# Feed-forward products turned round: 128 tokens as weights of TensorE, rows of 512 columns, the last 32 tokens in plain float32

### What is the reference?

```python
u = rms_norm(h, norm2_g[l])
gate, up = jnp.split(u @ w_gate_up[l], 2, axis=-1)
h = h + (jax.nn.silu(gate) * up) @ w_down[l]
```

### What does the change do?

In the feed-forward, the tokens become the stationary operand and the weights the moving one. Two units (a pair) now hold 512 columns by 512 rows of the weights, fetched in rows of 2 KB. For the first 128 of the 160 tokens a pair takes 12 matmuls of 512 columns on the rounded parts; for the last 32 tokens, 16 matmuls of 128 columns on the float32 weights as they landed, each quarter of the columns into its own 32 output rows. The plain ones come first in a step, and their own count (plain_used) joins the low part in freeing the landing place. Results have tokens in rows: VectorE and ScalarE handle 512 columns at a time, and TensorE turns them back by transposes, once per 16 units in gate and up (11 times) and once per 22 in down (4 times). The down stage has 88 units, none of them half as wide. The diff, cut to its core:

```diff
 DOWN_U = 6
-STAGES = [("qkv", 48), ("z", 54), ("out", 32), ("gu", 176), ("down", 96), ("in2", 52), ("out2", 32), ("wq", 32)]
+PAIRS, PAIR_U, BLOCK_U = 11, 16, 22
+STAGES = [("qkv", 48), ("z", 54), ("out", 32), ("gu", 176), ("down", 88), ("in2", 52), ("out2", 32), ("wq", 32)]
...
+            def row_source(g, name, j):
+                if name == "w_gu":
+                    n, half, s = j // PAIR_U, j // UKT % 2, j % UKT
+                    first, apart = 2 * UKT * n + 2 * half, 4
+                else:
+                    first, apart, s = 4 * DOWN_U * (j // BLOCK_U), DOWN_U, j % BLOCK_U
+                first += s // 4 + s % 2 * 2 * apart
+                k = 4 * (s // 2 % 2)
+                return A[name][first:first + apart + 1:apart, :, k * P:(k + 4) * P].rearrange("i p c -> p i c")
...
-                sp.dma_start(raw_of(g)[:, 0:width], A[name][j, :, 0:width]).then_inc(arrival_sem(g), 16)
+                        if before >= G0:
+                            sp.wait_ge(plain_used, before + 1 - G0)
+                source = row_source(g, name, j) if G0 <= g < B2 else A[name][j]
+                place = tiled(raw_of(g)) if G0 <= g < B2 else raw_of(g)
+                sp.dma_start(place, source).then_inc(arrival_sem(g), 16)
...
-            for n in range(FT):
-                if n >= 2:
-                    pe.wait_ge(up_sum, n - 1)
-                for j in range(2):
-                    for k in range(2):
-                        if n == j == 0 and k:
-                            pe.wait_ge(u_ready, 2 * DT)
-                        pair_unit(2 * (n % 2) + j, G0 + 4 * n + 2 * j + k, UHL, UKT * k, first=k == 0, last=k == 1,
-                                  cols=LATE).then_inc(w_used, 1)
-                    if n == j == 0:
-                        pe.wait_ge(res_ready, DT)
+            def landed_pair(g):
+                for n in range(2):
+                    pe.wait_ge(w_in[arrival(g + n)], 16 * FILL[g + n])
+            def plain_rows(r, g, plain, first, last):
+                for k in range(4):
+                    for q in range(4):
+                        at = q % 2 * 4 * P + k * P
+                        ins = pe.matmul(bank(r)[q * OWN:(q + 1) * OWN, 0:P], plain(k),
+                                        raw_of(g + q // 2)[:, at:at + P], start=first and k == 0, stop=last and k == 3)
+                ins.then_inc(plain_used, 2)
+            def rounded_rows(a, g, hi, lo, first, last, each=None):
+                for n in range(2):
+                    wait_split(pe, g + n)
+                for k in range(4):
+                    if each:
+                        pe.wait_ge(u_ready, each + k + 1)
+                    cols = slice(k * P, (k + 1) * P)
+                    for m, (x, w) in enumerate(((hi, hi_pair), (lo, hi_pair), (hi, lo_pair))):
+                        ins = pe.matmul(tiled(bank(a), P), x(k), tiled(w(g))[:, :, cols], start=first and k == m == 0,
+                                        stop=last and k == 3 and m == 2)
+                ins.then_inc(w_used, 2)
+            def turn_rows_back(done):
+                for c in range(4):
+                    pe.transpose(bank(4)[:, c * P:(c + 1) * P], EARLY_ROWS[:, c * P:(c + 1) * P], ident)
+                pe.transpose(bank(5)[:, 0:P], LAST_ROWS, ident).then_inc(done, 1)
+            def turn_product(n):
+                pe.wait_ge(product_made, 2 * n + 2)
+                if n:
+                    pe.wait_ge(gu_ev, n)
+                    pe.wait_ge(gh_ready, 2 * n)
+                turn_rows_back(gu_turned)
+            early = slice(W0, W0 + P)
+            for n in range(PAIRS):
+                if n:
+                    pe.wait_ge(gu_kept, 2 * n)
+                for half in range(2):
+                    if n and half:
+                        pe.wait_ge(product_made, 2 * n)
+                    for s in range(4):
+                        k0 = 4 * s
+                        g = G0 + PAIR_U * n + UKT * half + 2 * s
+                        fresh = n == half == 0
+                        if not fresh:
+                            landed_pair(g)
+                            plain_rows(2 * half + 1, g, lambda k: U_LAST[:, k0 + k, :], s == 0, s == 3)
+                        rounded_rows(2 * half, g, lambda k: uh[:, k0 + k, early], lambda k: ul[:, k0 + k, early],
+                                     s == 0, s == 3, each=DT + k0 if fresh else None)
+                        if fresh:
+                            if s == 0:
+                                pe.wait_ge(res_ready, DT)
+                            plain_rows(1, g, lambda k: U_LAST[:, k0 + k, :], s == 0, s == 3)
+                        if n and s == 2 and half == 0:
+                            turn_product(n - 1)
...
-            for d in range(DT):
-                if d < 2:
-                    pe.wait_ge(up_sum, FT - 1)
+            def turn_down(b):
+                pe.wait_ge(rows_kept, 2 * b + 2)
+                if b == 0:
+                    pe.wait_ge(gu_ev, PAIRS)
+                    pe.wait_ge(gh_ready, 2 * PAIRS)
                 else:
-                    pe.wait_ge(res_ready, DT + d - 1)
-                for q in range(DOWN_U):
-                    if d == 0:
-                        pe.wait_ge(gu_ev, min(UKT * (q + 1), FT))
-                    pair_unit(d % 2, D0 + DOWN_U * d + q, GHL, UKT * q, min(UKT, FT - UKT * q), q == 0,
-                              q == DOWN_U - 1, cols=slice(0, N1)).then_inc(w_used, 1)
+                    pe.wait_ge(res_ready, DT + 4 * b)
+                turn_rows_back(rows_turned)
+            pe.wait_ge(gu_kept, 2 * PAIRS)
+            for b in range(4):
+                if b == 1:
+                    pe.wait_ge(product_made, 2 * PAIRS)
+                if b >= 2:
+                    pe.wait_ge(rows_kept, 2 * b - 2)
+                for s in range(PAIRS):
+                    if b == 0:
+                        pe.wait_ge(gu_ev, s + 1)
+                        pe.wait_ge(gh_ready, 2 * s + 2)
+                    k0 = 4 * s
+                    landed_pair(D0 + BLOCK_U * b + 2 * s)
+                    plain_rows(2 * (b % 2) + 1, D0 + BLOCK_U * b + 2 * s, lambda k: G_LAST[:, k0 + k, :], s == 0,
+                               s == PAIRS - 1)
+                    rounded_rows(2 * (b % 2), D0 + BLOCK_U * b + 2 * s, lambda k: gh[:, k0 + k, :],
+                                 lambda k: gl[:, k0 + k, :], s == 0, s == PAIRS - 1)
+                    if s == 2 and b == 0:
+                        turn_product(PAIRS - 1)
+                    elif s == 2:
+                        turn_down(b - 1)
...
-            for n in range(FT):
-                g = G0 + 4 * n + W2
-                convert(g)
-                convert(g + 1)
-                act.wait_ge(gate_sum, n + 1)
-                act.activation(GS[:, n % 2, 0:N1], GS[:, n % 2, 0:N1], ACT.Silu).then_inc(gs_ready, 1)
-                convert(g + 2)
-                convert(g + 3)
-                act.wait_ge(gp_ready, n + 1)
-                act.activation(gh[:, n, :], bank(4 + n % 2)[:, 0:N1], ACT.Copy).then_inc(gh_ready, 1)
-            for d in range(DT):
-                for g in range(D0 + DOWN_U * (d + 1), min(D0 + DOWN_U * (d + 1) + 4, B2)):
-                    convert(g)
+            def high_parts(n):
+                act.wait_ge(gu_turned, n + 1)
+                act.activation(gh[:, 4 * n:4 * n + 4, :], bank(4).rearrange("p (c t) -> p c t", c=4), ACT.Copy)\
+                    .then_inc(gh_ready, 1)
+                act.activation(G_LAST[:, 4 * n:4 * n + 4, :], bank(5)[:, 0:P].rearrange("p (c t) -> p c t", c=4),
+                               ACT.Copy).then_inc(gh_ready, 1)
+            for n in range(PAIRS):
+                for u in range(PAIR_U):
+                    g = G0 + PAIR_U * n + u
+                    convert(g + W2)
+                    if n == 0 and u == 5:
+                        root(2, rstd[:, 0:N1], nrm[:, 0:N1])
+                    if n and u == 5:
+                        high_parts(n - 1)
+                    if u == 7:
+                        act.wait_ge(w_used, g + 1)
+                        if n:
+                            act.wait_ge(product_made, 2 * n)
+                        else:
+                            act.wait_ge(token_rstd, 1)
+                        act.activation(GS, bank(0), ACT.Silu, scale=TOKEN_RSTD[:, 0:1]).then_inc(gu_kept, 1)
+                        act.activation(GS_LAST, bank(1)[:, 0:P], ACT.Silu, scale=TOKEN_RSTD[:, 1:2]).then_inc(gu_kept, 1)
...
+            for b in range(4):
+                for u in range(BLOCK_U):
+                    g = D0 + BLOCK_U * b + u
+                    if g + W2 < B2:
+                        convert(g + W2)
+                    if b == 0 and u == 5:
+                        high_parts(PAIRS - 1)
+                    if b and u in (7, 9, 11, 13):
+                        norm_down(4 * (b - 1) + (u - 7) // 2)
+                act.wait_ge(w_used, g + 1)
```

(203 more changed lines are left out.)

1 line of the change is left out of this document (removed).

### What did one profiled run look like?

The page is one execution under the profiler, slowest core; times in us unless marked ns, Lnnn a source line. Parts: engine busy times, 40 slices in busy tenths (PEclk is TensorE's granted clock), DMA queues, the critical chain, the costliest instruction groups (busy, mean ns, idle before and its releaser), DMA issues.

```text
span 1564.0 us, 25936 instructions; the slowest of 8 cores (1551.9 to 1564.0 us)
## 1 busy us (share of the span) xinstructions
PE 1374.3 (88%) x10712; PEld 1117.6 (71%) x10712; DVE 875.5 (56%) x1369; ACT 689.8 (44%) x1124; POOL 706.5 (45%) x397
## 2 busy tenths in 40 slices
PE   4899999988888899999999999999986787378777
PEld 4887878877777799999999999999952322122222
DVE  5542677777445777666666665767735413333333
ACT  5434656656433377555555555555621221200000
POOL 1547744421666457655555555677720100332220
PEclk9999999989999999999999999999998897599999
DMA  7676644432000479877777777788999999499997
GB/s 222 209 208 192 178 131 137 141 116 81 16 17 17 141 231 294 266 251 255 256 252 252 261 245 255 216 239 254 257 285 331 335 329 312 136 335 331 337 335 252
DMA packets 91590, 348.38 MB, mean 223 GB/s; under 512 B 10272, under 2 KB 14512, under 8 KB 83152
## 3 DMA queue, kind: packets, MB, share of 16 engines
q1 hardware_dynamic: 76368, 272.24, 54.9%
q0 software_dynamic: 11936, 72.11, 14.5%
q10 hardware_dynamic: 3168, 2.36, 0.6%
HBM read 345.62 MB, written 1.05 MB: 222 GB/s over the span
## 4 chain that ended last, share of the span: by engine, by line
PE 58%; DMA 22%; DVE 12%; POOL 3%; ACT 3%; issue 2%; SPq 0%; ACTq 0%; DVEq 0%; POOLq 0%
PE ps L817 28%; PE ps L819 12%; DMA arena<-v,raw 10%; PE ps L804 4%; PE ps L1068 3%; DMA arena<-w_in 3%; DMA raw<-w_out 2%; PE ps L872 2%; DVE wl L1757 2%; POOL wl L692 2%; DMA under_w<-w_wq 1%; DMA arena<-w_wq 1%; PE ps L1344 1%; DMA xT<-x 1%; DMA under_w<-w_in 1%
## 5 line engine op out<-in xcount | busy, mean ns | idle before, releaser
L817 PE MATMUL ps<-uhl,wh 128*128 128x320 f32 (+2 forms) x1488 | 411.4, 358 | 28.4 <-DVE uhl L1736 19.4
L692 POOL TENSOR_TENSOR wl<-raw,wh 128x1024 fp32r<-128x1024 f32 x123 | 301.3, 2455 | 292.7 <-ACT wh L1374 291.8
L819 PE MATMUL ps<-uhl,wl 128*128 128x160 f32 (+2 forms) x1488 | 361.7, 243 | 0.0
L817 PEld LDWEIGHTS ps<-uhl,wh 128*128 128x128 f32 x1488 | 283.2, 190 | 37.9 <-issue 20.9
L1374 ACT ACTIVATE wh<-raw 128x1024 fp32r<-128x1024 f32 x226 | 230.3, 1040 | 170.0 <-PE ps L819 81.1
L819 PEld LDWEIGHTS ps<-uhl,wl 128*128 128x128 f32 x1488 | 288.0, 194 | 0.3 <-issue 0.2
L1757 DVE TENSOR_TENSOR wl<-raw,wh 128x1024 fp32r<-128x1024 f32 (+1 forms) x103 | 179.1, 1743 | 40.3 <-ACT wh L1374 40.3
L2305 DVE SCALAR_TENSOR_TENSOR arena<-arena,ps 128x2048 f32<-128x2048 f32 x32 | 73.2, 2288 | 134.2 <-DMA arena<-v,raw 134.2
L692 POOL TENSOR_TENSOR wl<-arena,wh 128x1024 fp32r<-128x1024 f32 x45 | 114.6, 2551 | 73.5 <-ACT wh L1374 73.5
L817 PE MATMUL ps<-uhl,more_w 128*128 128x320 f32 x464 | 123.2, 349 | 0.1
L817 PE MATMUL ps<-ghl,wh 128*128 128x320 f32 x448 | 121.0, 355 | 2.4 <-DVE wl L1757 2.4
(11 more groups left out here) (401 smaller groups left out, 2627.4 us busy)
## 6 DMA issues: line engine op xcount, KB each, us to landing
raw<-w_gu SPq DMA_DIRECT2D x88, 512.0 KB, 4.8
arena<-w_gu SPq DMA_DIRECT2D x88, 512.0 KB, 4.7
raw<-w_z SPq DMA_DIRECT2D x54, 512.0 KB, 4.5
raw<-w_qkv SPq DMA_DIRECT2D x48, 512.0 KB, 4.7
raw<-w_out SPq DMA_DIRECT2D x40, 512.0 KB, 5.0
raw<-w_down SPq DMA_DIRECT2D x40, 512.0 KB, 5.7
arena<-w_down SPq DMA_DIRECT2D x40, 512.0 KB, 5.9
under_w<-w_in SPq DMA_DIRECT2D x10, 1024.0 KB, 22.7
```

Source lines behind the costliest of these rows:

```text
L692: pool.tensor_tensor(w_lo(g)[:, 0:width], raw_of(g)[:, 0:width], w_hi(g)[:, 0:width].bitcast(F32), ALU.subtract).then_inc(lo_by["pool"], 1)
L817: pe.matmul(bank(b)[:, at:at + 2 * n].rearrange("p (n t) -> p n t", n=2), w_hi(g)[:, tile_c], pair[:, :, k0 + c, cols], start=first and c ...
L819: ins = pe.matmul(bank(b)[:, at:at + n], w_lo(g)[:, tile_c], pair[:, 0, k0 + c, cols], start=False, stop=last and c == kt - 1, skip_group_ ...
```

### How fast was the old version?

| | |
|---|---|
| median of 3 runs | 1564.37 us (1561.4 to 1570.44) |
| profiled execution | 1565.79 us |
| its span, slowest core | 1564.0 us (cores: 1551.9 to 1564.0) |
| TensorE matmuls busy | 1374.3 us, 88% |
| VectorE, ScalarE, GpSimd busy | 56%, 44%, 45% |
| HBM read | 345.62 MB, 222 GB/s over the span |

### What did the forecast say?

TensorE was taken to bound the feed-forward: 132 pairs at about 3.9 us make 515 us, plus 8 for turning back and first fill, 523 for 546. The 23 us won gave 1541 us, between 1505 and 1590.

### Faster or slower?

The edit saved 1.1% of the run time.

The kernel after takes 1547.53 us (median of 4, 1545.04 to 1553.77), before 1564.76 us (median of 4): a ratio of 0.9892, 95% interval 0.9851 to 0.9934. Some 17 us are won, 1.1%, by the interval 10 to 23. The profiled execution took 1548.51 us, its slowest core spans 1546.0.

A forecast was written before the change was run, and what follows sets the result against it.

The forecast's parts named there:

- The bound: Feed-forward: TensorE bounds it, busy 179.86 of 180 us in one stretch and 184.63 of 187 in another.
- The time before the change: Feed-forward, about 604 to 1150 us: some 546 us, with 4.08 us per pair in gate and up, 4.25 in down.
- The time after the change: Feed-forward: about 3.9 us per pair, from 2.8 rounded and 0.92 to 1.0 plain; 132 pairs take 515 us.
- Turning back: Feed-forward results: 15 times five transposes of 128 columns, together with the first fill, add an estimated 8 us.
- The conversions and the vector work: Feed-forward, per pair: conversions, splits and vector work shrink or stay under TensorE's time of about 3.9 us.
- The strongest rival: Feed-forward fetches: 2 KB rows hold transfers to about 220 GB/s, 4.8 us a pair, near 1650 us; slower overall had 0.22.
- Its sign: Down stage before: with some 2 KB rows it needs 0.87 for 246 GB/s; gate and up need 0.82 for 268.

### Why the prediction held, and where its sum was off

The forecast was 1541 us, from 1505 to 1590, faster by over 0.5% with a chance of 0.66; measured were 1547.5. It held in the direction and within its range; the gain came out at 17 us for the 23 forecast. Two sizes of its sum were wrong, by 12 us for the stages before the change and by 16 for those after, and they largely cancel in the gain: that it came out so near is in part luck.

**The bound.** It was said that TensorE bounds the feed-forward and that its time per pair of units is what counts. That is the main cause of the measured outcome: a pair took 16 weight tiles at 0.26 us, 4.16 us, and now takes 4.00 us with no gap; gate and up fell by 9.3 us and down by 9.1 on the mean of the cores, which is the 17 won within the noise. Two runs bear it out. With the weights fetched in rows of 4 KB the transfers eased from 0.94 to 0.78 busy and the kernel stayed at 1546.8 us; with that and a quarter of the plain products, steps fell to 3.34 us and the kernel to 1466.7.

Where the 0.16 us come from can be estimated by tokens. Before, a pair was 16 times 320 + 160 columns, 7680 in 4.16 us, 0.54 ns a column; by their share the first 128 of the 160 tokens took 3.33 us of it and the last 32 0.83. Now the 128 tokens take 6144 columns in 2.79 us, 0.45 ns a column, and the last 32 take 0.87 us and a change of 0.34. So the 128 tokens won 0.54 us a pair and the last 32 gave 0.38 back. Why a column took longer before was not tried; what the rows show is that weight loads were busy 179.7 of 180 us in gate and up before and 120.9 of 160 after.

**The time before the change.** The forecast put the two stages at 546 us, from 604 us on, and a pair in gate and up at 4.08. The first products of gate and up start near 591 us, inside the stretch that was given to the stage ahead, so the two stages took 558 us and a pair 4.16. This undersized what was there to be replaced, and by itself would have made the gain larger.

**The time after the change is the mis-sized term.** A pair was put at 3.9 us, from 2.8 for the rounded products (12 times the 0.239 us named for it are 2.87) and 0.92 to 1.0 for the plain ones. The products came out a little cheaper than that. With the plain products of two steps issued together, 24 rounded ones in a row take 5.78 us and 12 take 2.99, so 12 more cost 2.79; 64 plain passes take 1.88 us and 32 take 1.01, so 32 more cost 0.87. What the sum did not have is the change from one kind of product to the other and back, 0.34 us a pair, which brings 2.79 + 0.87 to 4.00. The same run measured it: the same matmuls took 7.66 us for 8.00 in two steps, and the kernel 1531.9 us. The trace of the changed kernel shows the place, though not the price, in the view of the waits of 640 to 960 us (us, times, longest): weight loads, which otherwise run ahead of the products, stand still for some 0.34 us ahead of a step's first plain product and for 0.2 ahead of its first rounded one, and wait for nothing that the profile shows.

```profile
PEld ps L1173 <- issue: 26.9, 79, 0.4
...
PEld ps L1187 <- issue: 15.2, 77, 0.2
```

With the plain products of two steps together these waits come 44 and 37 times on that kernel's slowest core, for 79 and 77.

The Trainium skill, TensorEngine Tiling (Array Packing), section Key Properties, states that changing the tiling mode drains TensorE; the rounded products use the whole array and the plain ones its quarters, and the measured 0.34 us for a change there and back agrees with it. In the run with two steps together, 12 rounded products behind the transposes, which use the whole array too, took 2.78 us, and 12 behind plain ones 2.99; this points to the shape, but no run changed the shape or the type of number by itself.

**The rest of the path.** Turning back was put at 8 us with the first fill: 15 times 0.55 us are 8.2, and with 132 steps of 4.00 us that makes 536 of the measured 539, so some 3 us of fill came on top. The conversions and the vector work stayed off the path, as forecast: TensorE was busy 160.0 of 160 us in gate and up.

**The way to the other side.** The strongest rival was that rows of 2 KB hold the transfers at 220 GB/s, near 1650 us. They did not: they moved 261 GB/s. But the transfers came close. With three quarters of the plain products left out and the narrow rows kept, gate and up still took 346 us on the mean of the cores (338 to 359), with transfers 0.96 busy at 263 GB/s on the slowest core, and the kernel stopped at 1518 us. The rival had the right place; the room was about 4% of the stage on the mean. Its sign was misread: down was taken to be dear for its few rows of 2 KB, 0.87 busy at 246 GB/s, yet with all rows of 2 KB it needed 0.80 for 258.

**Issuing the plain products ahead.** With the plain products behind the rounded ones in every step the kernel took 1555.1 us, ratio to before 0.9946 (0.9907 to 0.9984). Late landings then stand on the chain, and some 3 us of the gain go by the two stages, 8 by the medians; the intervals overlap.

### What carries over to other kernels?

Time a step as it repeats, from the start of one to the start of the next in the chain, on the kernel before as well: a stretch cut by eye can hide the start of a stage. When two kinds of matmul alternate on TensorE, put the price of the change into the sum beside the products (here 0.34 us in a step of 4.00), and ask whether neighbours of one kind can be issued together. When a step gets shorter, look at who stands next behind it: transfers at 0.93 of their time limit the next improvement, even though they cost nothing yet.

### What did the runs show of the hardware?

Rows of 2 KB were not dear by themselves. In down, rows of 2 KB needed 0.80 of the transfers for 258 GB/s, rows of 4 KB 0.79 for 261. In gate and up the same 2 KB rows needed 0.94 for 261 GB/s, and 4 KB rows 0.78 for 260. The Trainium skill, DMA: Bandwidth & Descriptors, section Specifications, puts the smallest transfer at line rate at 512 bytes; down agrees, gate and up do not. One difference that the diff shows is the distance in memory between the two rows that a fetch takes side by side, 4 units of 512 KB in gate and up and 6 in down; whether that distance is the cause was not tried.

Four plain products of 32 output rows run abreast with 128 moving columns as well as with 512. A pass of 128 columns took 27 ns; the second block of the kernel before starts the next four passes of 512 columns 0.46 us after the last four, which is 115 ns a pass and 29 ns for a quarter of its columns.
